# Loads of the dense tail moved under the delta rule, and two more raw weight buffers, in an eight-core hybrid decoder layer

## The chip, the cores and the metric

The kernel is one launch on all 8 cores of one Trainium2 chip. Each core has a matrix engine (PE in the rows), a vector engine (DVE), a scalar engine (ACT), a general engine (POOL) and a sync engine (SP), whose queue issues the DMAs here. The metric is the device time in microseconds of the slowest of the eight cores.

## The reference, cut to what matters

One layer: a combined projection, two parallel mixers (a diagonal state space and a delta rule), an output projection, a gated feed-forward part with a short convolution, and a per-layer embedding gate, all in float32.

```python
x = _rmsnorm(h, norm1_g); proj = x @ w_in
u, zr = proj[..., :D_SSM], proj[..., D_SSM:]
z = zr + (prev - zr) * shift_mu
y_a = _s5(u, ...)                      # state space
y_b, s_last = _rwkv7(z, ...)           # delta rule over positions
h = h + concat([y_a, y_b]) @ w_out     # from here on: the dense tail
x2 = _rmsnorm(h, norm2_g); up = x2 @ w_up
val, gate = up[..., :D_FF], up[..., D_FF:]
conv = conv_b + sum(gate_full[:, j:j + seq_len] * conv_w[j] for j in range(3))
h = h + (silu(conv) * val) @ w_down
h = h + (pe @ w_ple) * sigmoid(h @ w_pg)
y = _rmsnorm(h, final_g)
```

There are 2048 prompt positions and 8 samples of 8 positions, D_MODEL 1024, D_FF 2816.

## The kernel before, in words

The program runs four stages after one another: `project_in`, `state_space`, `delta_rule` and `dense_tail`. Each is a block with one instruction stream for each engine. At the end of a block the engines meet, and only then does the next block's first instruction run. Every core does the first three stages for the whole prompt as far as it needs it, and the tail for its own 266 columns: 256 prompt positions, two positions ahead of them, and one sample's 8 (`OWN_W` = 266). Memory that a stage allocates is given back at its end. What outlives the stages is `home` (among it `home.raw`, two blocks of 4 KB a partition, `home.x0` and `home.zo`), the mixed rows `u` and `yb`, and the buffers called `early`.

**The delta rule** runs turns of 128 positions. Its SP stream loads the projected rows `z` of turn t (`load(t)`, t from 1 to 16) as soon as turn t - 2 has left the buffer: the odd turns go into `rw_z`, the even ones into `home.raw`. Behind the last `load`, SP issues the first three blocks of `w_out` (`NEARLY` = 3) into `early`, then waits for the final states and stores them.

**The tail** works through a list of weight blocks of 128 rows by 1024 (`BLOCKS`): 8 of `w_out`, 44 of gate and value, 24 of `w_down`, 2 of `w_ple`, 8 of `w_pg`. A block i goes through four steps. SP loads it into `raw[i % NRAW]`, with `NRAW` = 4. ACT makes its rounded upper part (`weights_hi`, L1169, the rows' `tail_w_hi`). DVE makes the rest (`weights_lo`, L1246, `tail_w_lo`), which frees the raw buffer. PE multiplies three times, upper by upper and the two cross terms (`product`, L1364, 24 matmuls for a block). The slots of split weights are `NSLOT` = 6, and ACT and DVE run `AHEAD` = 5 blocks ahead of PE.

What stands at the tail's head in each stream sets the order around the change:

- SP: the rows `h` (`tail_h<-in_xT`, 1064 KB), block 3 into `tail_raw`, five small parameter loads, `p_rows`, then blocks 4 and on, each as soon as its raw buffer is free.
- POOL: two memsets (`ones`, `eps`), for which ACT and PE wait (`const_ready`).
- ACT: upper part of block 0, the eight row tiles of the mixed input (`mix_hi`, L1188), blocks 1 to 4, then for each m from 0: block m + 5, and once `h[m]` is there, `xn` (L1196) and its square (L1177).
- DVE: the same with the lower parts, and for each m: block m + 5, then `h[m]` += product m (L1305), then the lower part of `xn[m - 1]` (L1250). `h[0]` so stands behind the lower parts of blocks 0 to 5.
- PE: product 0, product 1, the mean square of `h[0]` (L1372), product 2, the mean square of `h[1]`, product 3 and so on. The mean square of `h[0]` needs ACT's square. Product m needs `h[m - 2]`. The first gate product needs the lower part of each `xn[k]` in turn.

Of the kernel before, what the change touches and what calls it, by code (L numbers as in the profile page):

```python
# [7 lines left out]
P = 128  # L8
# [1018 lines left out]

NEARLY = 3


def dense_tail(nc, ins, outs, u, yb, early, stored):

# [4 lines left out]

    NSLOT, NRAW = 6, 4
    AHEAD = NSLOT - 1
# [13 lines left out]
    with ExitStack() as ctx:  # L1053
# [4 lines left out]

        raw = [to for to, _ in early] + [e.sb(f"raw{i}", [P, KD, P]) for i in range(NEARLY, NRAW)]
        w = [both(f"w{i}", [P, KD, P]) for i in range(NSLOT)]  # L1060
        h = e.sb("h", [P, KD, OWN_W])
        xn = both("xn", [P, KD, OWN_W])
        f = both("f", [P, KF * FW])
        mix = [x[:, 0:KD * OWN_W].rearrange("p (k t) -> p k t", t=OWN_W) for x in f]
        f = [x[:].rearrange("p (k t) -> p k t", t=FW) for x in f]
        pe_rows, pr = e.sb("p_rows", [P, KP, FW]), both("p", [P, KP, FW])
        emb = e.sb("emb", [P, KD, FW])
        sq = e.sb("sq", [P, 2, OWN_W])
        rstd = e.sb("rstd", [P, OWN_W])
        gbuf = e.sb("gbuf", [P, 2, GW])  # L1070
        cv, sg = e.sb("cv", [P, 2, OWN_W]), e.sb("sg", [P, 2, OWN_W])
        sgr, fr = e.sb("sgr", [P, 2, FW]), e.sb("fr", [P, 2, FW])
        g2, gf = e.sb("g2", [P, KD]), e.sb("gf", [P, KD])
        cw = e.sb("cw", [P, KF, CONV + 1])
        st = e.sb("st", [P, KF, HALO])
        keep_p, keep_s = e.sb("keep_p", [P, KF, HALO]), e.sb("keep_s", [P, KF, HALO])
        past = e.sb("past", [P, 1])
        eps = e.sb("eps", [P, 1])
        ones = e.sb("ones", [P, P])
        bank = [e.ps(f"bank{i}", [P, 512]) for i in range(7)]  # L1080
        pa, pb, pd, pn = bank[0:2], bank[2:4], bank[4:6], bank[6]

        raw_in = [done for _, done in early] + [e.sem(f"raw_in{i}") for i in range(NEARLY, NRAW)]
        par_in, x_in, p_in, const_ready = e.sem("par_in"), e.sem("x_in"), e.sem("p_in"), e.sem("const_ready")
        w_hi, w_lo, block_mm = e.sem("w_hi"), e.sem("w_lo"), e.sem("block_mm")
# [10 lines left out]
        def rows_in(k):  # L1096
            if k < KU:
                return u[:, k, OWN_AT - FROM * L:OWN_AT - FROM * L + OWN_W]
            first = OWN_AT - FULL * TB
            return yb[:, k - KU, first:first + OWN_W]  # L1100

        def own(k):
            return h[:, k, HALO:]

        with nc.Block() as block:  # L1105
            @block.sync
            def _(sp):
                def load_w(i):
                    name, m, k0, n = BLOCKS[i]
                    if i >= NRAW:  # L1110
                        sp.wait_ge(w_lo, i - NRAW + 1)
                    sp.dma_start(raw[i % NRAW][:, 0:n, :], ins["w_" + name][m, :, k0:k0 + n, :]).then_inc(raw_in[i % NRAW], 16)


                sp.dma_start(h[:], ins["xT"][:, :, OWN_AT:OWN_AT + OWN_W]).then_inc(x_in, 16)
                for i in range(NEARLY, NRAW):
                    load_w(i)
                for to, name in ((g2, "norm2_g"), (gf, "final_g"), (cw, "conv_wb"), (st, "state_conv"), (past, "has_past")):
                    sp.dma_start(to[:], ins[name]).then_inc(par_in, 16)
                sp.dma_start(pe_rows[:], ins["pT"]).then_inc(p_in, 16)  # L1120
                for i in range(NRAW, NBLK):
                    load_w(i)
                sp.wait_ge(kept, 2 * KF)
                sp.dma_start(outs["conv_p"], keep_p[:]).then_inc(stored, 16)
                sp.dma_start(outs["conv_s"], keep_s[:]).then_inc(stored, 16)
                for half in range(2):
                    sp.wait_ge(y_ready, KU * (half + 1))
                    at_ = slice(KU * half, KU * (half + 1))
                    sp.dma_start(outs["yT"][:, at_, :], h[:, at_, HALO:]).then_inc(stored, 16)
                sp.wait_ge(stored, 16 * 4)  # L1130

            @block.gpsimd
            def _(pool):
                pool.memset(ones[:], 1.0 / D).then_inc(const_ready, 1)
                pool.memset(eps[:], RMS_EPS).then_inc(const_ready, 1)
                pool.wait_ge(par_in, 16 * 5)
                for ff in range(KF):
# [21 lines left out]
            def _(act):  # L1159
                act.wait_ge(const_ready, 2)  # L1160

                def weights_hi(i):
# [22 lines left out]

                weights_hi(0)
                for k in range(KD):
                    act.copy(mix[0][:, k, :], rows_in(k)).then_inc(mix_hi, 1)  # L1188
                for i in range(1, AHEAD):
                    weights_hi(i)  # L1190
                act.wait_ge(par_in, 16 * 5)
                for i in range(KD):
# [5 lines left out]
                for ff in range(KF):  # L1198
                    weights_hi(GATE0 + 2 * ff + AHEAD)
                    if ff == 0:  # L1200
                        root(0)
                        act.wait_ge(p_in, 16)
                        act.copy(pr[0][:], pe_rows[:]).then_inc(p_hi, 1)
                    weights_hi(GATE0 + 2 * ff + 1 + AHEAD)
                    act.wait_ge(conv_ready, ff + 1)
                    if ff >= 2:
                        act.wait_ge(sgr_ready, ff - 1)
                    act.activation(sg[:, ff % 2, :], cv[:, ff % 2, :], ACT.Silu).then_inc(silu_ready, 1)
                    act.wait_ge(f_ready, ff + 1)
                    act.copy(f[0][:, ff, :], fr[:, ff % 2, :]).then_inc(f_hi, 1)  # L1210
# [28 lines left out]
            def _(dve):  # L1239
                def weights_lo(i):  # L1240
                    if i >= NBLK:
                        return
                    n = BLOCKS[i][3]
                    hi, lo = w[i % NSLOT]
                    dve.wait_ge(w_hi, i + 1)
                    dve.tensor_tensor(lo[:, 0:n, :], raw[i % NRAW][:, 0:n, :], hi[:, 0:n, :].bitcast(F32), ALU.subtract).then_inc(w_lo, 1)  # L1246
# [46 lines left out]

                weights_lo(0)
                for k in range(KD):
                    dve.wait_ge(mix_hi, k + 1)
                    dve.tensor_tensor(mix[1][:, k, :], rows_in(k), mix[0][:, k, :].bitcast(F32), ALU.subtract).then_inc(mix_lo, 1)  # L1297
                for i in range(1, AHEAD):
                    weights_lo(i)
                dve.wait_ge(par_in, 16 * 5)  # L1300
                dve.wait_ge(x_in, 16)
                for m in range(KD):
# [47 lines left out]
            def _(pe):  # L1350
                pe.wait_ge(const_ready, 2)

                def parts(l, r):
                    return (l[0], r[0]), (l[0], r[1]), (l[1], r[0])

                def product(i, out, x, cols, first=True, last=True, ready=None):

                    _, _, k0, n = BLOCKS[i]
                    pe.wait_ge(w_lo, i + 1)
                    for k in range(n):  # L1360
                        if ready is not None:
                            pe.wait_ge(ready, k0 + k + 1)
                        for j, (l, r) in enumerate(parts([a[:, k, :] for a in w[i % NSLOT]], [a[:, k0 + k, cols] for a in x])):
# [11 lines left out]
                for m in range(KD):  # L1375
                    if m >= 2:
                        pe.wait_ge(mix_ready, m - 1)
                    product(m, pa[m % 2][:, 0:OWN_W], mix, every, ready=mix_lo if m == 0 else None)
                    if m:
                        mean_square(0, m - 1)  # L1380
# [20 lines left out]
                for i in range(KP):  # L1401
                    slot = w[(PLE0 + i) % NSLOT]
                    pe.wait_ge(w_lo, PLE0 + i + 1)
                    for m in range(M_PLE * i, M_PLE * (i + 1)):
# [89 lines left out]

def delta_rule(nc, ins, outs, scratch, home, yb, early, stored):

    with ExitStack() as ctx:
# [184 lines left out]
        with nc.Block() as block:  # L1682
            @block.sync
            def _(sp):
# [19 lines left out]
                for t in range(1, NB + 1):  # L1704
                    load(t)
                for i, (to, done) in enumerate(early):
                    sp.dma_start(to[:], ins["w_out"][i]).then_inc(done, 16)

# [7 lines left out]
            def _(pool):  # L1716
                pool.memset(geps[:], GN_EPS).then_inc(zero, 1)
                pool.memset(grown[:], 1.0).then_inc(zero, 1)

                pool.memset(S[0][:], 0.0).then_inc(zero, 1)  # L1720
                pool.wait_ge(zero, NZERO)

# [866 lines left out]
def hybrid_layer(nc, ins, outs, scratch):  # L2589
    with ExitStack() as ctx:  # L2590
# [13 lines left out]
        e = Env(nc, ctx, "early")  # L2604
        early = [(e.sb(f"raw{i}", [P, KD, P]), e.sem(f"raw_in{i}")) for i in range(NEARLY)]
        delta_rule(nc, ins, outs, scratch, home, yb, early, rwkv_stored)
        dense_tail(nc, ins, outs, u, yb, early, y_stored)

# [98 lines left out]
```

## Time and profile before

| | |
|---|---|
| median of 3 runs | 1210.31 us (1207.57 to 1220.89) |
| the profiled execution | 1209.56 us, of which 1207.8 us are the span of its slowest core, core 6, and 1.76 us lie around it |
| spans of the eight cores | 1197.2 to 1207.8 us |
| busy, core 6 | PE 89%, DVE 65%, ACT 46%, POOL 29% of the span |

The span is the time from a core's first instruction to its last. Times in rows count from the span's start. The share of busy time is a mean over four stages; the stretch of the change is the head of the tail, around 927 us on core 6.

### The profile page before, as it was taken

Reading aid. Unit: us, or ns where it says so; the run is one execution under the profiler, and the core shown is the slowest. Engines: PE = TensorE matmul, PEld = TensorE weight load, DVE = VectorE, ACT = ScalarE, POOL = GpSimd, SP = SyncE. Lnnn points to the kernel's source line nnn. Section 1 sums busy time; section 2 is a strip of 40 time slices with the busy share of each in tenths; the row PEclk is TensorE's granted clock in tenths of the full one; section 3 lists DMA queues with packets and bytes.
Section 4 is the critical chain, followed back from the end, with each engine's and each line's share of the span. In section 5 each row is a group of like instructions: output and inputs, shape, how many; then the busy total and the mean of one; then the engine's idle time right before and its main releaser. Section 6 shows DMA issues by size and latency. Waiting matters only on the chain. (4 is left out here: it accounts for less than half of the span.)

```text
span 1207.8 us, 33745 instructions; the slowest of 8 cores (1197.2 to 1207.8 us)
## 1 busy us (share of the span) xinstructions
PE 1070.3 (89%) x14354; PEld 1026.4 (85%) x14354; DVE 779.8 (65%) x1550; ACT 549.6 (46%) x1127; POOL 351.9 (29%) x512
## 2 busy tenths in 40 slices
PE   5899799999998376998999989999896799999996
PEld 5899799999987266888888888888885799999996
DVE  5677767944548825766767667765654578886453
ACT  5243233235633245556555665555433454444452
POOL 0002598801965003232322323332210023331000
PEclk9899899999988687999999999999998899999998
DMA  7725552545432610100001000111202545556641
GB/s 206 208 71 129 130 174 94 121 141 149 118 94 71 152 47 2 42 23 23 23 23 42 23 22 24 33 36 31 70 4 64 203 140 177 188 179 191 182 152 37
DMA packets 124966, 115.84 MB, mean 96 GB/s; under 512 B 30464, under 2 KB 111488, under 8 KB 124800
## 3 DMA queue, kind: packets, MB, share of 16 engines
q1 hardware_dynamic: 124816, 113.68, 32.9%
q8 instruction: 114, 1.87, 0.6%
q14 instruction: 36, 0.29, 0.1%
HBM read 95.77 MB, written 16.71 MB: 93 GB/s over the span
## 5 line engine op out<-in xcount | busy, mean ns | idle before, releaser
L1015 PE MATMUL in_pp<-in_x_hi,in_w_hi 128*128 128x416 f32 (+1 forms) x352 | 133.3, 379 | 30.2 <-DVE in_w_lo L815 30.2
L1016 PE MATMUL in_pp<-in_x_lo,in_w_hi 128*128 128x416 f32 (+1 forms) x352 | 126.9, 360 | 0.0
L1017 PE MATMUL in_pp<-in_x_hi,in_w_lo 128*128 128x416 f32 (+1 forms) x352 | 126.5, 359 | 0.0
L1364 PE MATMUL tail_bank<-tail_xn_hi,tail_w_hi 128*128 128x264 f32 (+1 forms) x416 | 120.4, 289 | 0.0
L1364 PE MATMUL tail_bank<-tail_xn_hi,tail_w_lo 128*128 128x264 f32 (+1 forms) x416 | 118.7, 285 | 0.0
L1364 PE MATMUL tail_bank<-tail_xn_lo,tail_w_hi 128*128 128x264 f32 (+1 forms) x416 | 118.6, 285 | 0.0
L2173 PE MATMUL rw_ring<-rw_XD,rw_Dpt 64*64 64x128 f32 (+1 forms) x1584 | 93.5, 256 | 18.8 <-DVE rw_XD L1894 18.2
L2034 ACT COPY rw_XD<-rw_ring 128x256 f32<-128x256 f32 x132 | 48.7, 369 | 122.2 <-PE rw_ring L2173 118.6
L1246 DVE TENSOR_TENSOR tail_w_lo<-early_raw,tail_w_hi 128x1024 fp32r<-128x1024 f32 (+1 forms) x65 | 77.7, 1196 | 35.3 <-ACT tail_w_hi L1169 35.1
L1015 PEld LDWEIGHTS in_pp<-in_x_hi,in_w_hi 128*128 128x128 f32 x352 | 69.5, 197 | 35.1 <-DVE in_w_lo L815 21.6
L2173 PEld LDWEIGHTS rw_ring<-rw_XD,rw_Dpt 64*64 64x64 f32 x1584 | 75.2, 134 | 27.3 <-DVE rw_XD L1894 16.3
L742 ACT ACTIVATE home_zo<-in_zrow,in_rest 128x416 f32<-128x416 f32 (+1 forms) x50 | 31.8, 636 | 137.5 <-issue 79.1
L1866 DVE STREAM_TRANSPOSE rw_Dpt<-rw_XD 128x256 f32<-128x256 f32 x99 | 43.8, 443 | 74.1 <-ACT rw_XD L2034 74.1
L815 DVE TENSOR_TENSOR in_w_lo<-home_raw,in_w_hi 128x1024 fp32r<-128x1024 f32 x38 | 60.5, 1591 | 47.1 <-ACT in_w_hi L709 46.5
L1364 PEld LDWEIGHTS tail_bank<-tail_xn_lo,tail_w_hi 128*128 128x128 f32 x416 | 78.7, 189 | 0.2
L1364 PEld LDWEIGHTS tail_bank<-tail_xn_hi,tail_w_lo 128*128 128x128 f32 x416 | 78.8, 189 | 0.0
L1364 PEld LDWEIGHTS tail_bank<-tail_xn_hi,tail_w_hi 128*128 128x128 f32 x416 | 78.4, 189 | 0.2
L1169 ACT CAST tail_w_hi<-early_raw 128x1024 fp32r<-128x1024 f32 (+1 forms) x65 | 65.6, 1025 | 23.3 <-PE tail_bank L1364 17.7
L1364 PE MATMUL tail_bank<-tail_f_hi,tail_w_hi 128*128 128x264 f32 (+1 forms) x240 | 71.6, 298 | 4.7 <-DVE tail_f_lo L1297 4.7
L1015 PE MATMUL in_pp<-drive_x,in_w_hi 128*128 128x416 f32 x208 | 73.6, 354 | 0.0
L1016 PE MATMUL in_pp<-drive_x,in_w_hi 128*128 128x416 f32 x208 | 72.9, 351 | 0.0
L1017 PE MATMUL in_pp<-drive_x,in_w_lo 128*128 128x416 f32 x208 | 72.2, 347 | 0.0
(414 smaller groups left out, 2951.4 us busy)
## 6 DMA issues: line engine op xcount, KB each, us to landing
home_raw<-in_w_in SPq DMA_DIRECT2D x38, 512.0 KB, 4.5
early_raw<-in_w_gate SPq DMA_DIRECT2D x22, 512.0 KB, 3.6
scratch_zr<-home_zo SPq DMA_DIRECT2D x36, 208.0 KB, 2.4
early_raw<-in_w_down SPq DMA_DIRECT2D x12, 512.0 KB, 4.6
early_raw<-in_w_val SPq DMA_DIRECT2D x11, 512.0 KB, 3.6
tail_raw<-in_w_val SPq DMA_DIRECT2D x11, 512.0 KB, 3.4
home_raw<-scratch_zr SPq DMA_DIRECT2D x7, 576.0 KB, 4.3
rw_z<-scratch_zr SPq DMA_DIRECT2D x6, 576.0 KB, 4.3
```

The costliest lines, as they stand in the source:

```text
L742: act.activation(zo[:, place(i), 0:W], zrow[q % 2][:, 1:1 + W], ACT.Copy, scale=rest[:, z:z + 1]).then_inc(own_ready, 1)
L815: dve.tensor_tensor(w[b % 2][1][:], raw[raw_of(b)], w[b % 2][0][:].bitcast(F32), ALU.subtract).then_inc(w_lo, 1)
L1015: pe.matmul(out, wh[:, k, :], of_slot(xh, x, k), start=(k == 0), stop=False)
L1016: pe.matmul(out, wh[:, k, :], of_slot(xl, x, k), start=False, stop=False)
L1017: mm = pe.matmul(out, wl[:, k, :], of_slot(xh, x, k), start=False, stop=(k == KD - 1))
L1169: act.copy(w[i % NSLOT][0][:, 0:n, :], raw[i % NRAW][:, 0:n, :]).then_inc(w_hi, 1)
L1246: dve.tensor_tensor(lo[:, 0:n, :], raw[i % NRAW][:, 0:n, :], hi[:, 0:n, :].bitcast(F32), ALU.subtract).then_inc(w_lo, 1)
L1364: mm = pe.matmul(out, l, r, start=first and k == 0 and j == 0, stop=last and k == n - 1 and j == 2)
L1866: dve.transpose(out, in_).then_inc(dve_out[q], 1)
L2034: act.copy(M[q]["Dp"], b[:, :, C:] if stage in ("D4", "D8") else b).then_inc(act_out[q], 1)
L2173: last = pe.matmul(out[h, j, :], l[h, j], by, start=alone or (opens and n == 0 and j == 0), stop=alone or (closes and n == len(terms) - 1 ...
```

## The change

- `Early`, a new class, holds what the tail needs early and lives through the delta rule: four raw blocks (`NEARLY` = 4), `h`, the parameters, `p_rows`, the constants `ones` and `eps`, and buffers for the mixed input of their own, which before lay in `f`. `NCAST` is 0, so no split block lies in it.
- The delta rule's SP stream issues the four blocks of `w_out` behind `load(4)`, and `h`, the five parameters and `p_rows` behind `load(6)`. Its POOL stream sets `ones` and `eps` at its start.
- The tail has six raw buffers: the four early ones and the two blocks of `home.raw`. Its SP stream begins with blocks 4 and 5. Its small work tiles lie in `home.x0` and `home.zo`.
- The waits for `x_in`, `p_in` and `const_ready` are gone. One wait, for `par_in` at 7 loads, stands where that for the parameters stood.

```diff
-NEARLY = 3
+NEARLY = 4
+NCAST = 0
+TAIL_PAR = ("norm2_g", "final_g", "conv_wb", "state_conv", "has_past", "pT")
+class Early:
+    def __init__(self, e):
+        self.raw = [e.sb(f"raw{i}", [P, KD, P]) for i in range(NEARLY)]
...
+        self.h = e.sb("h", [P, KD, OWN_W])
+        self.mix = e.sb("mix_hi", [P, KD, OWN_W], F32R), e.sb("mix_lo", [P, KD, OWN_W], F32R)
...
-    NSLOT, NRAW = 6, 4
+    NSLOT, NRAW = 6, NEARLY + 2
...
-        raw = [to for to, _ in early] + [e.sb(f"raw{i}", [P, KD, P]) for i in range(NEARLY, NRAW)]
+        raw = early.raw + [home.raw[:, i] for i in range(NRAW - NEARLY)]
...
+        def wait_block(eng, sem, i):
+            if i >= NCAST:
+                eng.wait_ge(sem, i + 1 - NCAST)
...
                     if i >= NRAW:
-                        sp.wait_ge(w_lo, i - NRAW + 1)
+                        wait_block(sp, w_lo, i - NRAW)
...
-                sp.dma_start(h[:], ins["xT"][:, :, OWN_AT:OWN_AT + OWN_W]).then_inc(x_in, 16)
-                for i in range(NEARLY, NRAW):
-                    load_w(i)
-                for to, name in ((g2, "norm2_g"), (gf, "final_g"), (cw, "conv_wb"), (st, "state_conv"), (past, "has_past")):
-                    sp.dma_start(to[:], ins[name]).then_inc(par_in, 16)
-                sp.dma_start(pe_rows[:], ins["pT"]).then_inc(p_in, 16)
-                for i in range(NRAW, NBLK):
+                for i in range(NEARLY, NBLK):
                     load_w(i)
...
-                act.wait_ge(const_ready, 2)
...
-                dve.wait_ge(par_in, 16 * 5)
-                dve.wait_ge(x_in, 16)
+                dve.wait_ge(par_in, n_par)
...
                 for t in range(1, NB + 1):
                     load(t)
-                for i, (to, done) in enumerate(early):
-                    sp.dma_start(to[:], ins["w_out"][i]).then_inc(done, 16)
+                    if t == 4:
+                        for i, to in enumerate(early.raw):
+                            sp.dma_start(to[:], ins["w_out"][i]).then_inc(early.raw_in[i], 16)
+                    if t == 6:
+                        sp.dma_start(early.h[:], ins["xT"][:, :, OWN_AT:OWN_AT + OWN_W]).then_inc(early.par_in, 16)
+                        for to, name in zip(early.par, TAIL_PAR):
+                            sp.dma_start(to[:], ins[name]).then_inc(early.par_in, 16)
...
                 pool.memset(S[0][:], 0.0).then_inc(zero, 1)
+                pool.memset(early.ones[:], 1.0 / D)
+                pool.memset(early.eps[:], RMS_EPS)
```

The queue of SP at the head of the tail, before. In such rows stand the line, the operation, what it writes and reads, and the shape.

```order
L1115 DMA tail_h<-in_xT 128x8x266
L1112 DMA tail_raw3<-in_w_out 128x1024
L1119 DMA tail_g2<-in_norm2_g 128x8
L1119 DMA tail_gf<-in_final_g 128x8
L1119 DMA tail_cw<-in_conv_wb 128x88
L1119 DMA tail_st<-in_state_conv 128x44
L1119 DMA tail_past<-in_has_past 128x1
L1120 DMA tail_p_rows<-in_pT 128x528
L1112 DMA early_raw0<-in_w_out 128x1024
L1112 DMA early_raw1<-in_w_out 128x1024
```

And the same place now:

```order
L1137 DMA home_raw<-in_w_out 128x1024 x2
L1137 DMA early_raw0<-in_w_out 128x1024
L1137 DMA early_raw1<-in_w_out 128x1024
L1137 DMA early_raw2<-in_w_gate 128x1024
L1137 DMA early_raw3<-in_w_val 128x1024
```

Blocks 4 and 5 are now the first two issues of the stage; before, blocks 4 and 5 stood ninth and tenth, behind `h`, block 3, the parameters and `p_rows`.

The queue of SP in the delta rule now, from turn 4's load of `z` to turn 7's (buffer numbers left out here, so `g` is `g2`):

```order
L1711 DMA home_raw<-scratch_zr 128x9x128
L1720 DMA early_raw<-in_w_out 128x1024 x4
L1711 DMA rw_z<-scratch_zr 128x9x128
L1711 DMA home_raw<-scratch_zr 128x9x128
L1722 DMA early_h<-in_xT 128x8x266
L1724 DMA early_g<-in_norm_g 128x8
L1724 DMA early_gf<-in_final_g 128x8
L1724 DMA early_cw<-in_conv_wb 128x88
L1724 DMA early_st<-in_state_conv 128x44
L1724 DMA early_past<-in_has_past 128x1
L1724 DMA early_p_rows<-in_pT 128x528
L1711 DMA rw_z<-scratch_zr 128x9x128
```

Before, only the 16 loads of `z` stood there, and the three early blocks behind the last of them. Now four blocks stand between turn 4's load and turn 5's, and seven issues between turn 6's and turn 7's.

The queue of ACT at the head of the tail, before:

```order
L1169 CAST tail_w3_hi<-tail_raw3 128x1024
L1169 CAST tail_w4_hi<-early_raw0 128x1024
L1169 CAST tail_w5_hi<-early_raw1 128x1024
L1196 ACTIVATE tail_xn_hi<-tail_h,tail_g2 128x266
L1177 ACTIVATE tail_sq<-tail_h 128x266
L1169 CAST tail_w0_hi<-early_raw2 128x1024
```

And now:

```order
L1183 CAST tail_w3_hi<-early_raw3 128x1024
L1183 CAST tail_w4_hi<-home_raw 128x1024
L1183 CAST tail_w5_hi<-home_raw 128x1024
L1211 ACTIVATE tail_xn_hi<-early_h,early_g2 128x266
```

The order is the same; block 3 is read from an early buffer, and blocks 4 and 5 from buffers that no earlier block of the tail has to leave.

## Rows read from the trace of the kernel before

**Rows 1.** The cores: span, and mean granted clock of the matrix engine.
```profile
core 0: 1206.2 us, clock 0.960
...
core 5: 1207.1 us, clock 0.962
core 6: 1207.8 us, clock 0.957
```

**Rows 2.** The chain that ended last, core 6: start us, us, what.
```profile
926.97 0.20 POOL tail_ones L1134
...
945.98 1.25 PE tail_bank L1372 x2
947.23 4.56 PE tail_bank L1364 x24
951.79 0.45 PE tail_bank L1372 x2
952.24 2.99 PE tail_bank L1364 x24
```

**Rows 3.** Timeline of core 6: start us, us, engine, line, operation, [idle before <-releaser].
```profile
932.23 2.35 DVE L1246 TENSOR_TENSOR tail_w_lo<-early_raw,tail_w_hi 128x1024 fp32r<-128x1024 f32 x2
...
937.53 0.28 PE L1364 MATMUL tail_bank<-tail_f_hi,tail_w_lo 128*128 128x266 f32 x1
937.86 1.04 ACT L1169 CAST tail_w_hi<-tail_raw 128x1024 fp32r<-128x1024 f32 x1 [5.16 <-DMA tail_raw<-in_w_out]
...
942.32 1.04 ACT L1169 CAST tail_w_hi<-early_raw 128x1024 fp32r<-128x1024 f32 x1 [0.97 <-DMA early_raw<-in_w_out]
...
944.63 0.43 DVE L1305 TENSOR_TENSOR tail_h<-tail_bank,tail_h 128x266 f32<-128x266 f32 x1
```

**Rows 4.** The same chain on core 5.
```profile
927.05 0.20 POOL tail_ones L1134
...
944.91 1.26 PE tail_bank L1372 x2
946.16 4.90 PE tail_bank L1364 x24
```

**Rows 5.** The same chain on core 0.
```profile
923.08 0.20 POOL tail_ones L1134
...
943.72 1.25 PE tail_bank L1372 x2
```

**Rows 6.** Windows of core 6: busy of each engine, PEclk, DMA share, GB/s.
```profile
924.00:925.00 1.00, 0.38 (x12) 0.38 (x14) 0.55 (x1) 0.00 (x0) 0.00 (x0) 1.00 0.00 0
...
940.00:941.00 1.00, 0.00 (x0) 0.00 (x0) 0.16 (x1) 0.70 (x1) 0.20 (x1) 0.73 0.63 254
```

**Rows 7.** Timeline of core 6, DVE: h[1] and h[7], then the last `xn_lo`.
```profile
948.04 0.43 DVE L1305 TENSOR_TENSOR tail_h<-tail_bank,tail_h 128x266 f32<-128x266 f32 x1
...
968.98 0.43 DVE L1305 TENSOR_TENSOR tail_h<-tail_bank,tail_h 128x266 f32<-128x266 f32 x1
...
970.00 0.50 DVE L1250 SCALAR_TENSOR_TENSOR tail_xn_lo<-tail_h,tail_g,tail_xn_hi 128x266 fp32r<-128x266 f32 x1 [0.18 <-ACT tail_xn_hi L1196]
```

**Rows 8.** Block 3's cast on core 0.
```profile
935.45 1.04 ACT L1169 CAST tail_w_hi<-tail_raw 128x1024 fp32r<-128x1024 f32 x1 [6.64 <-DMA tail_raw<-in_w_out]
```

**Rows 9.** SP's issues in the delta rule, core 6.
```profile
583.48 0.36 SPq L1699 DMA_DIRECT2D home_raw<-scratch_zr  x1
608.58 0.36 SPq L1699 DMA_DIRECT2D rw_z<-scratch_zr  x1
```

**Rows 10.** The tile rw_z, 583 to 660 us: duration ns, first and last start us.
```profile
L1970 ACT ACTIVATE rw_p_th<-rw_z x1: 310/310/310, 618.6 to 618.6; 64x128 f32<-64x128 f32 x1
```

**Rows 11.** The tile home_raw, 633 to 690 us: its loads.
```profile
DMA to landing us min/median/max: 4.3/4.6/5.0
```

**Rows 12.** POOL's first waiting instruction of the delta rule, core 6.
```profile
451.97 1.74 POOL L1761 TENSOR_SCALAR rw_p_t<-rw_p_a,home_derived 128x128 f32<-128x128 f32 x4 [6.46 <-ACT rw_p_a L1985]
```

**Rows 13.** Windows of core 6, the tail behind its head.
```profile
973.00:1164.00 191.00, 191.00 (x1562) 191.00 (x1561) 141.30 (x238) 87.11 (x121) 40.96 (x109) 1.00 0.58 179
```

More of the change, by code:

```diff
@@ L1025, in _, with rows_of_u, dense_tail @@
                         mean_square(NORM_AT[b - 1])
-NEARLY = 3
-def dense_tail(nc, ins, outs, u, yb, early, stored):
-    NSLOT, NRAW = 6, 4
+NEARLY = 4
[4 more added lines that the diff above has]
+        self.raw = [e.sb(f"raw{i}", [P, KD, P]) for i in range(NEARLY)]
+        self.w = [(e.sb(f"w{i}_hi", [P, KD, P], F32R), e.sb(f"w{i}_lo", [P, KD, P], F32R)) for i in range(NCAST)]
+        self.h = e.sb("h", [P, KD, OWN_W])
+        self.mix = e.sb("mix_hi", [P, KD, OWN_W], F32R), e.sb("mix_lo", [P, KD, OWN_W], F32R)
+        self.g2, self.gf = e.sb("g2", [P, KD]), e.sb("gf", [P, KD])
+        self.cw = e.sb("cw", [P, KF, CONV + 1])
+        self.st = e.sb("st", [P, KF, HALO])
+        self.past = e.sb("past", [P, 1])
+        self.pe_rows = e.sb("p_rows", [P, KP, FW])
+        self.eps, self.ones = e.sb("eps", [P, 1]), e.sb("ones", [P, P])
+        self.par = (self.g2, self.gf, self.cw, self.st, self.past, self.pe_rows)
+        self.raw_in = [e.sem(f"raw_in{i}") for i in range(NEARLY)]
+        self.par_in = e.sem("par_in")
+def rows_of_u(u, k):
+    return u[:, k, OWN_AT - FROM * L:OWN_AT - FROM * L + OWN_W]
+def dense_tail(nc, ins, outs, u, yb, home, early, stored):
+    NSLOT, NRAW = 6, NEARLY + 2
     AHEAD = NSLOT - 1
@@ L1057, in both @@
             return e.sb(name + "_hi", shape, F32R), e.sb(name + "_lo", shape, F32R)
-        raw = [to for to, _ in early] + [e.sb(f"raw{i}", [P, KD, P]) for i in range(NEARLY, NRAW)]
-        w = [both(f"w{i}", [P, KD, P]) for i in range(NSLOT)]
-        h = e.sb("h", [P, KD, OWN_W])
+        raw = early.raw + [home.raw[:, i] for i in range(NRAW - NEARLY)]
+        w = early.w + [both(f"w{i}", [P, KD, P]) for i in range(NCAST, NSLOT)]
+        h, mix = early.h, early.mix
         xn = both("xn", [P, KD, OWN_W])
@@ L1063, in dense_tail @@
         f = both("f", [P, KF * FW])
-        mix = [x[:, 0:KD * OWN_W].rearrange("p (k t) -> p k t", t=OWN_W) for x in f]
         f = [x[:].rearrange("p (k t) -> p k t", t=FW) for x in f]
-        pe_rows, pr = e.sb("p_rows", [P, KP, FW]), both("p", [P, KP, FW])
+        pe_rows, pr = early.pe_rows, both("p", [P, KP, FW])
         emb = e.sb("emb", [P, KD, FW])
[L1068 to L1075, printed above, removed]
+        small = home.x0[:, 0:5 * 2 * OWN_W].rearrange("p (i b t) -> p i b t", i=5, b=2)
+        sq, cv, sg = [small[:, i] for i in range(3)]
+        sgr, fr = [small[:, i, :, 0:FW] for i in range(3, 5)]
+        rstd = home.zo[:, 3, 0:OWN_W]
+        gbuf = home.zo[:, 0:2, 0:GW]
+        g2, gf, cw, st, past, eps, ones = early.g2, early.gf, early.cw, early.st, early.past, early.eps, early.ones
@@ L1076, in dense_tail @@
         keep_p, keep_s = e.sb("keep_p", [P, KF, HALO]), e.sb("keep_s", [P, KF, HALO])
-        past = e.sb("past", [P, 1])
-        eps = e.sb("eps", [P, 1])
-        ones = e.sb("ones", [P, P])
         bank = [e.ps(f"bank{i}", [P, 512]) for i in range(7)]
         pa, pb, pd, pn = bank[0:2], bank[2:4], bank[4:6], bank[6]
-        raw_in = [done for _, done in early] + [e.sem(f"raw_in{i}") for i in range(NEARLY, NRAW)]
-        par_in, x_in, p_in, const_ready = e.sem("par_in"), e.sem("x_in"), e.sem("p_in"), e.sem("const_ready")
+        raw_in = early.raw_in + [e.sem(f"raw_in{i}") for i in range(NEARLY, NRAW)]
@@ L1085, in dense_tail @@
+        par_in, n_par = early.par_in, 16 * (1 + len(TAIL_PAR))
         w_hi, w_lo, block_mm = e.sem("w_hi"), e.sem("w_lo"), e.sem("block_mm")
@@ L1097, in rows_in @@
             if k < KU:
-                return u[:, k, OWN_AT - FROM * L:OWN_AT - FROM * L + OWN_W]
+                return rows_of_u(u, k)
             first = OWN_AT - FULL * TB
@@ L1103, in own @@
             return h[:, k, HALO:]
+        def wait_block(eng, sem, i):
+            if i >= NCAST:
+                eng.wait_ge(sem, i + 1 - NCAST)
+        k_left = KU if NCAST else 0
         with nc.Block() as block:
@@ L1133, in _ @@
             def _(pool):
-                pool.memset(ones[:], 1.0 / D).then_inc(const_ready, 1)
-                pool.memset(eps[:], RMS_EPS).then_inc(const_ready, 1)
-                pool.wait_ge(par_in, 16 * 5)
+                pool.wait_ge(par_in, n_par)
                 for ff in range(KF):
@@ L1184, in root @@
                     act.activation(rstd[:, 0:n], pn[:, 0:n], ACT.Sqrt, bias=eps[:, 0:1]).then_inc(rms_ready, 1)
-                weights_hi(0)
-                for k in range(KD):
+                if not NCAST:
+                    weights_hi(0)
+                for k in range(k_left, KD):
                     act.copy(mix[0][:, k, :], rows_in(k)).then_inc(mix_hi, 1)
-                for i in range(1, AHEAD):
+                for i in range(max(NCAST, 1), AHEAD):
                     weights_hi(i)
-                act.wait_ge(par_in, 16 * 5)
+                act.wait_ge(par_in, n_par)
                 for i in range(KD):
@@ L1201, in _ @@
                         root(0)
-                        act.wait_ge(p_in, 16)
                         act.copy(pr[0][:], pe_rows[:]).then_inc(p_hi, 1)
@@ L1244, in weights_lo @@
                     hi, lo = w[i % NSLOT]
-                    dve.wait_ge(w_hi, i + 1)
+                    wait_block(dve, w_hi, i)
                     dve.tensor_tensor(lo[:, 0:n, :], raw[i % NRAW][:, 0:n, :], hi[:, 0:n, :].bitcast(F32), ALU.subtract).then_inc(w_lo, 1)
@@ L1292, in f_rows_lo @@
                     dve.tensor_tensor(f[1][:, ff, :], fr[:, ff % 2, :], f[0][:, ff, :].bitcast(F32), ALU.subtract).then_inc(f_lo, 1)
-                weights_lo(0)
-                for k in range(KD):
-                    dve.wait_ge(mix_hi, k + 1)
+                if not NCAST:
+                    weights_lo(0)
+                for k in range(k_left, KD):
+                    dve.wait_ge(mix_hi, k - k_left + 1)
                     dve.tensor_tensor(mix[1][:, k, :], rows_in(k), mix[0][:, k, :].bitcast(F32), ALU.subtract).then_inc(mix_lo, 1)
-                for i in range(1, AHEAD):
+                for i in range(max(NCAST, 1), AHEAD):
                     weights_lo(i)
-                dve.wait_ge(par_in, 16 * 5)
-                dve.wait_ge(x_in, 16)
+                dve.wait_ge(par_in, n_par)
                 for m in range(KD):
@@ L1350, in _, with product @@
             def _(pe):
-                pe.wait_ge(const_ready, 2)
                 def parts(l, r):
                     return (l[0], r[0]), (l[0], r[1]), (l[1], r[0])
-                def product(i, out, x, cols, first=True, last=True, ready=None):
+                def product(i, out, x, cols, first=True, last=True, ready=None, given=0):
                     _, _, k0, n = BLOCKS[i]
-                    pe.wait_ge(w_lo, i + 1)
+                    wait_block(pe, w_lo, i)
                     for k in range(n):
-                        if ready is not None:
-                            pe.wait_ge(ready, k0 + k + 1)
+                        if ready is not None and k0 + k >= given:
+                            pe.wait_ge(ready, k0 + k + 1 - given)
                         for j, (l, r) in enumerate(parts([a[:, k, :] for a in w[i % NSLOT]], [a[:, k0 + k, cols] for a in x])):
@@ L1377, in _ @@
                         pe.wait_ge(mix_ready, m - 1)
-                    product(m, pa[m % 2][:, 0:OWN_W], mix, every, ready=mix_lo if m == 0 else None)
+                    product(m, pa[m % 2][:, 0:OWN_W], mix, every, ready=mix_lo if m == 0 else None, given=k_left)
                     if m:
@@ L1402, in _ @@
                     slot = w[(PLE0 + i) % NSLOT]
-                    pe.wait_ge(w_lo, PLE0 + i + 1)
+                    wait_block(pe, w_lo, PLE0 + i)
                     for m in range(M_PLE * i, M_PLE * (i + 1)):
@@ L1492, in at_end, with delta_rule @@
     return (turn - FULL) * len(POST_DVE) + POST_DVE.index(name) + 1
-def delta_rule(nc, ins, outs, scratch, home, yb, early, stored):
+def delta_rule(nc, ins, outs, scratch, home, u, yb, early, stored):
     with ExitStack() as ctx:
@@ L2604, in hybrid_layer @@
         e = Env(nc, ctx, "early")
-        early = [(e.sb(f"raw{i}", [P, KD, P]), e.sem(f"raw_in{i}")) for i in range(NEARLY)]
-        delta_rule(nc, ins, outs, scratch, home, yb, early, rwkv_stored)
-        dense_tail(nc, ins, outs, u, yb, early, y_stored)
+        early = Early(e)
+        delta_rule(nc, ins, outs, scratch, home, u, yb, early, rwkv_stored)
+        dense_tail(nc, ins, outs, u, yb, home, early, y_stored)
 def kernel(**inputs):
```

## The prediction

> **What bounds the kernel now.** The reader begins with the spans of the cores, since the slowest one is the metric: cores 6, 5 and 0 end at 1207.8, 1207.1 and 1206.2 us [rows 1]. The chain of waits comes next. From the head of the tail on, it runs almost wholly through PE, and behind its head PE is busy for 191 of 191 us at full clock [rows 13], so nothing behind the head can hide a change at the head: a microsecond there is one of the total. Then the head itself, in the chain and the timeline of core 6. Call S the first instruction of the tail, 926.97 us, and R the start of the first mean square, 945.98 [rows 2]. PE is done with product 1 at 937.53 + 0.28 = 937.81 [rows 3] and then stands for 8.17 us, until R. What ends last in that wait is read backwards from R: the square needs h[0], h[0] is made at 944.63, behind the lower parts of blocks 3, 4 and 5 on DVE, and those wait for ACT's casts, which wait for DMAs: block 3's cast begins at 937.86 after 5.16 us of waiting for its DMA, block 5's at 942.32 after 0.97 us [rows 3]. The DMAs are late because SP issues blocks 4 and 5 behind h, block 3 and six small loads. The wait has a second price: the granted clock is at half (1.2 GHz) when PE resumes. The mean square and product 2 take 1.25 + 4.56 = 5.81 us there, and the next pair 0.45 + 2.99 = 3.44 at 2.4 GHz [rows 2].
>
> **The change, part by part.**
>
> Where R falls without the DMA waits. With `const_ready` gone, ACT begins at S and not 0.27 us behind it (the memset of `ones` alone is 0.20 us [rows 2]). DVE's lower part of block 1 began at 932.23, that is S + 5.26, and waited for no DMA, so it comes to S + 4.99. Blocks 1 to 5 are five lower parts; two of them took 2.35 us with their overlap [rows 3], so one takes 1.16 to 1.18, and five end at S + 4.99 + 5 x 1.16 = S + 10.8. There h[0] starts. From h[0] to R it was 945.98 - 944.63 = 1.35 us [rows 2, 3]. R comes to S + 12.15, against S + 19.01 on core 6. That is a gain of 6.9 us. The six casts on ACT are earlier in the order than DVE needs them, if the blocks are there.
>
> Do blocks 4 and 5 land in time? DVE wants block 5's upper part at S + 9.6, ACT so wants its data at S + 8.5, and block 4's at S + 7.3. SP issues both at once at S. The trace shows no load that stands alone at this place. The nearest rows are block 3's, which came behind h: 1064 + 512 = 1576 KB. On core 0 it had landed at 935.45 = S + 12.4, the worst of the eight, on core 6 at 937.86 = S + 10.9 [rows 2, 3, 5, 8]. Scaled by size (1024 of 1576 KB) that gives S + 8.1 at worst and S + 7.1 on core 6. From below, the steady loads of z, 576 KB, land in 4.3 us [rows 11]. I take S + 7, in time; the upper end is S + 12.4 itself, which is a rival below. Block 6 needs early buffer 0, free when block 0's lower part is done at about S + 2.3, and is wanted only at R: 9 us of room.
>
> The clock. PE ends product 1 at 937.81 - 0.27 = S + 10.6, and R is S + 12.15: the wait shrinks from 8.17 to about 1.6 us. At 940 us, over 2 us into the old wait, the granted clock of the slice is 0.73, on its way down; in the sparse last stretch of the delta rule, where PE is busy for 0.38 of a microsecond and idle for the rest, it is still 1.00 [rows 6]. A wait of 1.6 us between two full products is nearer to the second, so I take the clock to hold. Then the mean square and product 2 cost 3.44 and not 5.81: 2.4 us more on core 6. On core 5 they took 1.26 + 4.90 = 6.16 [rows 4], so 2.7 us.
>
> The Trainium skill has the rule for this place (TensorE: Matmul & The Clock Gate, Part 1: The HAM clock gate): the throttled state is the default, and only sustained activity of the array lifts it to the full clock. Taken as speaking against any idle time, it leaves the 2.4 to 2.7 us unearned, the second rival's time; the trace's own rows in that sparse stretch show that gaps as such do not cost the clock.
>
> What is late next. Behind R the loop of ACT and DVE (cast of a block, its lower part, h[m], xn, square) sets h[m]. h[0] to h[1] took 948.04 - 944.63 = 3.41 us without a wait for PE [rows 3, 7], and PE's own period is 3.44. Before, the slow product 2 gave this loop 2.4 us of lead; now it runs level with PE. h[7] then falls at h[0] + 7 x 3.41 = R + 22.5, the last xn_lo starts 1.02 us behind it and takes 0.50 [rows 7], so it is ready at R + 24.0. PE ends product 7 at R + 6 x 3.44 = R + 20.6, does a mean square, and wants that tile seven eighths into the first gate product, at R + 21.1 + 7 x 0.37 = R + 23.7. That is a wait of some 0.3, with the tile before it some 0.5 us. I take 0.5 off, and 0 to 1 as its bounds.
>
> The loads under the delta rule. Four blocks go out behind turn 4's z, seven loads behind turn 6's. Both stand on SP's queue ahead of the next z load, which is 25.1 us later (583.48 to 608.58), and that z is first read at 618.6, 10.0 us after its issue, while loads land within 5.0 us [rows 9 to 11]. So there are 25.1 + 5 us for at most 2048 KB, which at core 0's rate (1576 KB in 12.4 us) take 16 us. I cost this at nothing; the cover is those 30 us. Could the transfers slow the engines? The z loads do not visibly, so 0, with 1 us as the upper bound. The three early blocks that stood at 850 us go away, nobody waited for them. The two memsets go to a POOL that then waits 6.46 us for ACT [rows 12]. Nothing.
>
> Two more raw buffers behind the head: PE waits for nothing there [rows 13], so deeper loads bring nothing, and the small tiles' new places cost nothing.
>
> **The sum, by core.** Core 6: 1207.8 - 6.9 - 2.4 + 0.5 = 1199.0. Core 5: R was 944.91 - 927.05 = S + 17.86, so it gains 5.7 + 2.7 - 0.5 = 7.9 and ends at 1199.2. Core 0: R was 943.72 - 923.08 = S + 20.64, so it gains 8.5 and, with core 5's clock share, 10.7 in all: 1195.5 [rows 1, 2, 4, 5]. Core 5 becomes the slowest by a hair. With the 1.76 us around the span, which belong to the profiled execution of 1209.56, this is **1201.0 us**, 8.6 less. The median of the three runs is 0.75 us above the profiled one, inside their own spread; I leave the number where it is.
>
> **The rivals.**
>
> 1. The clock falls although the wait is short. For it: the clock does fall in the long wait on cores 5 and 6, and the short one begins at the same place. Against it: the rows of the sparse stretch. R is the same, product 2 is slow, and the lead returned to the loop saves the 0.5. Core 5: 1207.1 - 5.7 = 1201.4, the time 1203.2.
>
> 2. The two blocks land late. If they come as late as block 3 did on core 0, at S + 12.4, R is that plus a cast (1.05), a lower part (1.16) and 1.35, S + 16.0; the clock falls too. Core 5 gains 1.9 us, the time is 1207. Anything between is possible; the middle, 1205, stands for it. For it: all eight cores load at once there. Against it: the queue ahead of them is empty.
>
> 3. Slower than before: the early loads make z late. The place is turns 5 and 7. It begins to cost when the four blocks take over 30 us, a rate under 68 KB a us, half of what core 0 had at its worst; it outweighs the gain once z is 8.6 us late, at 53 KB a us. At 50 KB a us the blocks take 41 us, z is 11 late, and the time is 1201 + 11 = 1212. At 40 it would be 1222.
>
> 4. The gain is larger. If the cores that end last gain what core 0 gains and the 0.5 is not lost, 11.3, core 6 ends at 1196.5 and the time is 1198.3; should core 6 and 5 also have been a little slow in this execution (the range of spans is 10 us with the same work), 1196.
>
> That the change does not do what it says would show as R unmoved. The order of the queues excludes it: nothing stands ahead of blocks 4 and 5 now.
>
> **How the numbers follow.** The forecast, 1199 to 1203, has a chance of 0.60; the clock rival 0.13; late blocks 0.12, between 1203 and 1207; z late 0.05; the larger gain 0.10, 1195 to 1199. The range runs from 1197 to 1206: it leaves out z late, half of the larger gain, and the latest of the late blocks. One per cent, about what a measurement of this kernel can tell from no change, is 12.1 us, and a time under 1198.2 would be faster by more: 0.11, from the fourth rival and the edge of the forecast. Slower by over 1% needs the third rival at its worst or something that I do not see: 0.05. Within 1%: 0.84.
>
> **What the profile of the changed kernel would show.** R - S near 12.2 us on every core, and nearly equal among them, where it was 17.9 to 20.6 on the three named. The wait before the first mean square at 1.6 us and ended by ACT's square, with no DMA wait in front of ACT's casts of blocks 3 to 5. The chain's first mean square and product 2 at 0.45 and 2.99 us, or 1.25 and over 4 if the clock fell. A small new wait of the first gate product for the last xn_lo. Issues of z still 25.1 us apart, and S where it was, to 1 us. S later by more would make the prediction wrong, and so would a slow core that the head of the tail does not explain.

## The result

The changed kernel takes 1202.31 us (median of 22 runs, 1198.99 to 1267.84), the kernel before 1221.03 us (median of 22, 1207.57 to 1262.17). The ratio is 0.9898, with a 95% interval of 0.9867 to 0.9929: faster by 1.0%, and within 2%. It is not the ratio of the two medians, which is 0.985: as the next paragraph shows, one median lies in a higher group of runs and the other in a lower one. The profiled execution took 1201.11 us, the one of before 1209.56.

The runs of before lie in two groups, 9 at 1207.6 to 1210.3 (median 1208.6) and 11 at 1220.9 to 1224.6 (median 1222.2). Those of the changed kernel lie at 1199.0 to 1204.9 (17, median 1201.7) and 1211.6 to 1213.8 (3). Two runs of each kernel, at 1234 to 1268 us, are slow ones and not in the comparison. In the three runs of the changed kernel at 1211.6 to 1213.8, two neighbouring cores have a granted clock of 0.939 to 0.944 and end at 1209.2 to 1212.0 us, while the other six have 0.962 or more. Lower group against lower group the change is worth 1208.6 - 1201.7 = 6.9 us, 0.6%; the rest of the ratio is how often the upper group came up. Of the upper runs of before the times alone are on record, so what made them is open, and so is whether the change has a part in their number.

The spans of the cores, which answer to [rows 1]:

```profile
core 0: 1197.8 us, clock 0.962
core 1: 1194.0 us, clock 0.966
core 2: 1197.0 us, clock 0.966
core 3: 1192.3 us, clock 0.969
core 4: 1199.3 us, clock 0.963
core 5: 1194.6 us, clock 0.970
core 6: 1193.5 us, clock 0.969
core 7: 1195.9 us, clock 0.969
```

Core 4 is the slowest in this execution, where core 5 was forecast, and it is so by 1.5 us. To see why, every core's span is cut into four: the start of the delta rule (SP's first DMA of it), the tail's head S (SP's first DMA of the tail), the first mean square R, the end. For core 4 these are 441.84, 927.22, 939.25 and 1199.3.

| us | before, median of 8 cores (range) | after, median (range) |
|---|---|---|
| start of the delta rule | 440.9 (437.9 to 444.6) | 440.9 (438.8 to 443.6) |
| from there to S | 481.8 (481.1 to 482.8) | 482.3 (480.7 to 485.4) |
| S to R | 17.7 (15.5 to 20.6) | 12.02 (12.02 to 12.03) |
| R to the end | 261.9 (261.1 to 262.5) | 259.9 (259.8 to 260.1) |

Two stretches are shorter, by 5.7 and 1.9 us. One is a little longer on the median core and 3 us longer on core 4 than on the median. Each in turn.

**The head of the tail.** The timeline of core 4 around S, which answers to [rows 2, 3]. Of a row the bracket gives the idle time before it and what ended it.

```profile
927.22 0.81 SPq L1137 DMA_DIRECT2D home_raw<-in_w_out  x2
...
927.23 1.04 ACT L1183 CAST tail_w_hi<-early_raw 128x1024 fp32r<-128x1024 f32 x1 [3.00 <-PEq L1694]
...
932.22 3.49 DVE L1260 TENSOR_TENSOR tail_w_lo<-early_raw,tail_w_hi 128x1024 fp32r<-128x1024 f32 x3
933.54 1.99 ACT L1183 CAST tail_w_hi<-home_raw 128x1024 fp32r<-128x1024 f32 x2
...
935.63 2.35 DVE L1260 TENSOR_TENSOR tail_w_lo<-home_raw,tail_w_hi 128x1024 fp32r<-128x1024 f32 x2
...
937.90 0.43 DVE L1319 TENSOR_TENSOR early_h<-tail_bank,early_h 128x266 f32<-128x266 f32 x1
...
939.25 0.72 PE L1384 MATMUL tail_bank<-home_x,early_ones 128*128 128x266 f32 x2 [1.18 <-ACT home_x L1191]
```

ACT's casts of blocks 4 and 5 (`home_raw`) begin at 933.54 = S + 6.3, at once behind block 3's, with no wait for a DMA. The two loads had landed before: issued at S, they took 4.1 us in the median on core 4, and 3.9 to 4.9 on the eight cores (SP's queue, two blocks, KB each, median us to landing):

```profile
home_raw<-in_w_out SPq DMA_DIRECT2D x2, 512.0 KB, 4.1
```

DVE goes from block 1 to block 5 without a wait, and h[0] starts at S + 10.7. PE waits 1.18 us for the square, not 8.17. On the eight cores R - S is the same to 0.01 us, where it spread over 5 us before. That is what a fixed row of instructions gives, and not what a transfer that ends last gave.

**The clock, and the loop behind R.** Windows of core 4, with the granted clock third from the end of a row:

```profile
938.00:939.00 1.00, 0.07 (x1) 0.00 (x0) 0.33 (x1) 0.64 (x2) 0.00 (x0) 1.00 0.98 299
939.00:940.00 1.00, 0.76 (x4) 0.69 (x5) 0.00 (x0) 1.00 (x2) 0.00 (x0) 1.00 1.03 422
```

The clock stays at its upper level (2.4 GHz) through the wait, and so it does on core 7, where the wait is the longest of the eight:

```profile
936.01 0.72 PE L1384 MATMUL tail_bank<-home_x,early_ones 128*128 128x266 f32 x2 [1.72 <-ACT home_x L1191]
935.00:936.00 1.00, 0.00 (x0) 0.00 (x0) 0.09 (x1) 0.88 (x3) 0.00 (x0) 1.00 1.05 303
```

At S itself the clock is at its lower level (1.2 GHz) in both kernels, core 6 of before and core 4 of the changed one:

```profile
927.00:928.00 1.00, 0.00 (x0) 0.00 (x0) 0.00 (x0) 0.76 (x1) 0.20 (x2) 0.50 0.00 0
928.00:929.00 1.00, 0.00 (x0) 0.00 (x0) 0.69 (x1) 1.00 (x4) 0.00 (x0) 0.50 1.05 209
```

So the sparse end of the delta rule, which the prediction read at 924 us with the clock at 1.00 [rows 6], was followed by half clock before product 0. That slows product 0 in both kernels and does not move R, since h[0] waits for DVE and not for PE.

The chain of core 4, in order of time (start us, us, what), then shows what is late next. It answers to the second half of [rows 2]:

```profile
939.19 0.94 ACT tail_w_hi L1183
940.16 1.23 DVE tail_w_lo L1260
941.39 0.36 DVE early_h L1319
941.79 0.40 issue
942.19 0.41 ACT home_x L1191
942.60 0.95 ACT tail_w_hi L1183
943.57 1.23 DVE tail_w_lo L1260
944.80 0.36 DVE early_h L1319
...
961.84 0.36 DVE early_h L1319
962.22 0.53 ACT tail_xn_hi L1211
962.77 0.51 DVE tail_xn_lo L1264
...
963.32 0.64 PE tail_bank L1376 x3
```

h[1] is made at 941.39 and h[2] at 944.80, 3.41 us apart, and so on to h[7] at 961.84 and the last `xn_lo` at 962.77. For some 24 us the chain runs through ACT and DVE and not through PE. PE loses little by it, since its own period is as long: 0.26 us is its one wait, at the last `xn_lo`:

```profile
963.32 0.19 PEld L1376 LDWEIGHTS tail_bank<-tail_xn_hi,tail_w_hi 128*128 128x128 f32 x1 [0.26 <-DVE tail_xn_lo L1264]
```

**The delta rule.** SP's issues on core 4, which answer to [rows 9]:

```profile
441.84 0.34 SPq L1714 DMA_DIRECT2D rw_seg<-in_seg  x1
...
530.54 0.36 SPq L1711 DMA_DIRECT2D home_raw<-scratch_zr  x1
530.95 3.33 SPq L1720 DMA_DIRECT2D early_raw<-in_w_out  x4
559.30 0.38 SPq L1711 DMA_DIRECT2D rw_z<-scratch_zr  x1
584.39 0.38 SPq L1711 DMA_DIRECT2D home_raw<-scratch_zr  x1
584.82 2.11 SPq L1722 DMA_DIRECT2D early_h<-in_xT  x1
...
610.50 0.38 SPq L1711 DMA_DIRECT2D rw_z<-scratch_zr  x1
635.60 0.38 SPq L1711 DMA_DIRECT2D home_raw<-scratch_zr  x1
```

A turn is 25.10 us from issue to issue. Behind the four blocks it is 559.30 - 530.54 = 28.76, and behind h and the parameters 610.50 - 584.39 = 26.11; the turns between and after are at 25.09 and 25.10. So the turns with the early transfers cost core 4 3.66 + 1.01 = 4.67 us. The queue of SP itself is not what is late: its last issue of a block ends at 534.28, and the next z goes out at 559.30, when its buffer is free. PE's timeline shows where the time goes. Core 4, some 9 us behind the issue of z:

```profile
539.09 0.68 PE L2192 MATMUL rw_ring<-rw_Xt,rw_Dpt 64*64 64x64 f32 x16
...
539.58 0.38 PE L2192 MATMUL rw_ring<-rw_XD,rw_Dpt 64*64 64x128 f32 x2
...
541.68 1.63 PE L2192 MATMUL rw_ring<-rw_XD,rw_Dpt 64*64 64x128 f32 x13 [1.73 <-issue]
```

and the same place in the kernel before, core 6:

```profile
541.83 0.68 PE L2173 MATMUL rw_ring<-rw_Xt,rw_Dpt 64*64 64x64 f32 x16
...
542.31 1.07 PE L2173 MATMUL rw_ring<-rw_XD,rw_Dpt 64*64 64x128 f32 x16
```

A group of 16 matmuls without a wait inside ran in one piece before. Now it stops behind its second matmul for 1.73 us, with "issue" as the cause: no engine, no DMA of the program and no semaphore releases it. Behind the stop the clock is at its lower level (1.2 GHz), which makes the rest:

```profile
538.00:540.00 2.00, 1.87 (x53) 1.52 (x49) 0.63 (x2) 1.79 (x5) 1.41 (x2) 1.00 1.03 379
540.00:542.00 2.00, 0.32 (x4) 0.32 (x5) 0.24 (x1) 0.83 (x2) 0.00 (x0) 0.94 0.91 361
542.00:544.00 2.00, 2.00 (x29) 2.00 (x26) 0.03 (x1) 0.37 (x1) 0.00 (x0) 0.50 0.20 72
544.00:546.00 2.00, 2.00 (x25) 1.76 (x24) 1.05 (x3) 0.76 (x3) 0.00 (x0) 0.71 0.00 0
```

The stop falls within a DMA share of 0.91 to 1.03, and the core's DMA queues have two for instructions beside the program's own. The page of the changed kernel's profile, whole execution:

```profile
q8 instruction: 114, 1.87, 0.7%
```

That is 114 transfers of 16 KB. PE's 14354 matmuls and 14354 weight loads are 85% of the 33744 instructions profiled, and 1.87 MB over 28708 is 65 bytes for each, so q8 is taken here as PE's queue. On core 6 of before it brings nothing from 533.3 to 537.9 and one transfer in 538 to 538.9, that is 4.7 us behind the issue of turn 4's z (533.28):

```profile
q1 hardware_dynamic: 1168, 0.59, 47.0%
...
q8 instruction: 1, 0.02, 6.9%
```

On core 4 of the changed kernel it brings nothing from 530.55 to 539.35, while the blocks move on q1, and its transfer starts at 539.35, 8.8 us behind z (530.54). The two lines are for 530.55 to 539.35 and 539.3 to 540.4:

```profile
q1 hardware_dynamic: 1430, 1.58, 62.4%
...
q8 instruction: 1, 0.02, 5.5%
```

It has landed at 540.33, and PE goes on at 541.68. The Trainium skill states the mechanism that fits (Runtime: NRT & Kernel Launch, Instruction fetch mechanics): each engine's instruction memory is filled in pages by DMAs of its own, ahead of use. The trace agrees: such DMAs are there (q8), the one behind z of turn 4 started 4.1 us later than before, and PE, with instructions still to come, stopped until 1.35 us behind its landing. Next, all eight cores.

### The profile page after: what moved, and what is told of

The parts are those of the page before. It is cut to its first block and busy times, and to the rows that moved or that the text cites. A ratio compares the mean times of both kernels' runs of the same rounds, so it can differ in the third digit from the quotient of the medians.

```text
span 1199.3 us, 33744 instructions; the slowest of 8 cores (1192.3 to 1199.3 us)
## 1 busy us (share of the span) xinstructions
PE 1068.1 (89%) x14354; PEld 1024.3 (85%) x14354; DVE 779.5 (65%) x1550; ACT 549.4 (46%) x1127; POOL 351.5 (29%) x512
## 3 DMA queue, kind: packets, MB, share of 16 engines
q8 instruction: 114, 1.87, 0.7%
## 5 line engine op out<-in xcount | busy, mean ns | idle before, releaser
L2192 PE MATMUL rw_ring<-rw_XD,rw_Dpt 64*64 64x128 f32 (+1 forms) x1584 | 94.6, 257 | 20.6 <-DVE rw_XD L1913 18.3
L1260 DVE TENSOR_TENSOR tail_w_lo<-early_raw,tail_w_hi 128x1024 fp32r<-128x1024 f32 (+1 forms) x58 | 68.5, 1184 | 28.2 <-ACT tail_w_hi L1183 28.2
L1016 PEld LDWEIGHTS in_pp<-in_x_lo,in_w_hi 128*128 128x128 f32 x352 | 69.5, 198 | 1.1 <-issue 0.3
L1017 PEld LDWEIGHTS in_pp<-in_x_hi,in_w_lo 128*128 128x128 f32 x352 | 69.1, 196 | 0.7
```

The source lines that it names most:

```text
L1016: pe.matmul(out, wh[:, k, :], of_slot(xl, x, k), start=False, stop=False)
L1017: mm = pe.matmul(out, wl[:, k, :], of_slot(xh, x, k), start=False, stop=(k == KD - 1))
L2192: last = pe.matmul(out[h, j, :], l[h, j], by, start=alone or (opens and n == 0 and j == 0), stop=alone or (closes and n == len(terms) - 1 ...
```

## The experiments

No kernel beside these two was run, so nothing here isolates a cause by an edit. What the two traces give instead is eight cores each, which did the same work with other timing. Three comparisons between them carry weight.

**The turn behind the four blocks, core by core.** In the kernel before the turn is 25.09 to 25.11 us on all eight cores, and no PE wait in 530 to 560 us is put down to "issue". The q8 transfer starts 4.6 to 5.2 us behind the issue of z. The table has the changed kernel; in the rows of the q8 transfer and of PE's third matmul the times are us behind the issue of turn 4's z.

| core | 0 | 1 | 2 | 3 | 4 | 5 | 6 | 7 |
|---|---|---|---|---|---|---|---|---|
| turn behind the blocks, us | 26.18 | 25.77 | 26.44 | 25.52 | 28.76 | 26.70 | 25.50 | 26.63 |
| q8 transfer starts | 7.8 | 7.1 | 8.1 | 7.1 | 8.8 | 8.1 | 7.1 | 8.1 |
| it has landed | 8.8 | 8.1 | 9.1 | 8.2 | 9.8 | 9.1 | 8.2 | 9.3 |
| PE's third matmul of the group | 10.15 | 9.74 | 10.41 | 9.48 | 11.14 | 10.67 | 9.47 | 10.60 |
| PE's wait for "issue", us | 0.7 | 0.3 | 1.0 | none | 1.7 | 1.3 | none | 1.2 |
| turn behind h, us | 25.47 | 25.36 | 26.46 | 25.37 | 26.11 | 25.37 | 25.29 | 25.37 |

Up to the second matmul of the group PE is in step with the kernel before on every core, to 0.1 us. The third starts at 9.15 on core 6 of before. In the changed kernel it is late on all eight cores, by 0.3 to 2.0 us, also on cores 3 and 6 where the profile lists no wait; it is always this same instruction, and it starts 1.2 to 1.6 us behind the landing. That lateness and 0.1 us more is what the turn loses on seven cores; core 4 loses 1.6 us more, which is the half clock behind its stop. The later the transfer, the later PE, and with PE in step until then a later request for it is not likely: what is left is that the transfer stood behind the blocks. The request itself is not in the trace, and no run spreads the blocks to prove it.

All eight turns behind the four blocks are longer than all of before: the loss belongs to the change. The turns behind h are 25.29 to 26.46 on the eight cores against 25.10; the two long ones, on cores 2 and 4, are those with the latest q8 transfers there (8.9 and 8.5 us behind z, against 6.8 to 7.7) and the only ones with a listed stop, of 1.1 and 0.7 us. The kernel before has 25.37 and 25.36 at that turn too on two of its cores (2 and 7), so 0.3 us there can come without the change.

**Late turns of the delta rule.** Something shorter stands against that loss. From z of turn 14 to z of turn 16 it was 28.67 + 36.5 us on six cores of before, and is 28.35 + 35.17 on all of after. On core 6 of before the clock was at half at about 839 us:

```profile
838.00:840.00 2.00, 2.00 (x25) 2.00 (x22) 0.00 (x0) 1.04 (x2) 1.71 (x2) 0.52 0.00 0
840.00:842.00 2.00, 2.00 (x28) 2.00 (x26) 0.00 (x0) 0.37 (x1) 0.00 (x0) 0.63 0.03 8
```

The two cores of before without it (0 and 7) took 35.50 and 34.84 us for the second of these turns and had half clock later, around 913 us. So such a stretch costs 1.0 to 1.7 us, and it came once on every core of before. In the changed kernel none of the eight has it between 804 and 908 us, and core 6 alone has it at 910 to 914. The first of the two turns is 0.3 us shorter on all eight cores, without half clock in either kernel. Whether the edit moves this, or the phase in which the chip happened to be, one execution of each can't say.

**Landing at the head.** Before, ACT's cast of block 3 waited 1.6 to 6.6 us for its DMA and that of block 4 another 1.3 to 3.5, on every core, and R - S ran from 15.5 to 20.6 us. After, no such wait is listed and R - S is 12.02 on all.

What would settle the open points, and was not tried: the four blocks one to a turn, and the parameters in turns of their own, on which the stops should vanish if a long row of transfers makes them; more blocks in one row, on which they should grow; and h[m] ahead of the lower part of block m + 5 on DVE, which by the rows above could bring h[0] and R some 1.2 us forward (an estimate, one lower part) and take the loop off the chain.

## Why the prediction was right or wrong

The prediction put 0.84 on a change within 1%, and it came out faster by 1.02%, to which it had given 0.11. The time of 1202.31 us lies inside its range, but two steps failed. The first is the base under "how the numbers follow": it took 1210.31 us as the one level of the kernel before, and 11 of the 20 compared runs lie 13.6 us above the other 9. The second is the term of 0 for the loads under the delta rule, which cost up to 4.7 us. The two push the measured gain in opposite ways, so that the range holds is in part luck. By the steps:

- **R.** Forecast S + 12.15, measured 12.02 on all eight cores. The working (ACT 0.27 us earlier, five lower parts, 1.35 us to R) stood.
- **Blocks 4 and 5 in time.** Forecast to land at about S + 7, to be needed from S + 7.3. They landed 3.9 to 4.9 us behind their issue at S, and ACT came to them at S + 6.3. The estimate of S + 7 was too late, on the safe side. The late-block rival is out.
- **The clock.** Forecast to hold through a wait of 1.6 us: the wait was 1.2 to 1.7 on seven cores and 0.3 on core 2, and the clock held on all eight. The first rival is out (the prediction once calls it the second). The mean square and product 2 cost 3.4 us. The reason given is weaker than the outcome: after the sparse stretch that it leaned on, the clock was at 0.50 at 927 us (core 6 of before), and core 4 of the changed kernel had half clock behind a stop of 1.73 us in the delta rule, as long as core 7's wait of 1.72 that kept it. That the head kept it is not worked out from anything shown, and in that part luck.
- **What is late next.** Forecast: the loop at 3.41 us behind R and a wait for the last `xn_lo` of 0.5 us in sum. Measured: the loop at 3.41, the wait 0.26. R to the end was forecast 1.9 us shorter on core 6 (2.4 less 0.5) and is 1.9 shorter on the median of the cores.
- **The loads under the delta rule.** This step failed. The prediction costed them at nothing and named the 30 us until z is needed as the cover. z was indeed never late, so the third rival, built on it, did not happen either. But the price came by another way that the prediction had not: PE's own instructions, whose transfer came 7.1 to 8.8 us behind z where it had come at 4.6 to 5.2. The price was 0.4 to 3.7 us in the turn behind the blocks and up to 1.4 us behind h, against a bound of 1 us. It decided which core ends last: core 4 without its 4.7 us would have ended at 1194.6, and the slowest core at 1197.8. The prediction had named the sign itself, S later by more than 1 us and a slow core that the head does not explain: from the start of the delta rule to S core 4 took 485.4 us, 3.5 more than the median of before.
- **Not in the sum:** the 1.6 us that turns 14 to 16 became shorter. It hides most of the failed step on the median core (481.8 to 482.3). On core 4, beside it, the delta rule also began 2.8 us earlier (441.84) than on core 5 of before (444.64), from which the forecast was made. So the profiled execution is 8.45 us faster and looks like the 8.6 forecast: 4.7 us lost, 1.6 and 2.8 won, none of the three in the sum. That nearness is luck.
- **The base and the limit.** The gain of 8.6 us was held against one profiled execution and the median of three runs, 1210.31. Against the lower group of 22 runs the gain measured is 6.9, 0.6%; the ratio over all compared runs is 1.0%, since more than half of those runs of before lie 13.6 us higher. The prediction's 1201.0 / 1210.31 = 0.9923 lies inside the measured interval, but its chances treated the spread of before as that of three runs. A level at 1221 was in those three, as the one value of 1220.89, and the prediction took no notice of it. The 0.11 for "faster by over 1%" came from a larger effect, and the effect was smaller: it is the groups that carried the ratio past 1%.

## What to carry to other kernels

A load is not free because its data path is idle and its buffer early. Here a row of four blocks of 512 KB went with PE's instruction transfer 2.5 to 4.1 us later, so look in the turn that a row is put under for waits that no engine releases, and consider spreading the row. When a wait for a DMA is taken away, compute the loop that runs beside it, since it may already be as long as the bound engine's own period. And before a small effect is put into classes, look at whether the runs of the kernel before lie in one group or two.

## What the runs showed of the hardware

- PE stopped inside a group of independent matmuls, at the same instruction on all eight cores, while the DMA engines were 0.91 to 1.03 busy (core 4). PE's queue of instruction transfers (q8) had brought nothing for 7.1 to 8.8 us behind the issue of z, where it was 4.6 to 5.2 before, and PE went on 1.2 to 1.6 us behind the landing. The turn lost 0.4 to 3.7 us.
- One stop of 1.73 us in an otherwise busy stretch of the delta rule was followed by half clock until about 545 us, while waits of 1.18 us on the same core and of 1.72 us on core 7, both at the tail's head, were not.
- With 2 MB queued behind it, the load of z of turn 4 took 7.5 us from issue to landing, where such loads took 4.3 to 5.0 [rows 11]. It was in time.
- In three of 22 runs two neighbouring cores (0 and 1, or 6 and 7) had a clock of 0.939 to 0.944 and ended at 1209.2 to 1212.0 us, with the other six at 1190.9 to 1201.2.
